# Halo logits of a differential attention: plain fp32 products in four column groups instead of three fp32r products over zero-padded queries

**Trace summary.** One profiled execution on the slowest core, in us unless ns is written; L12 is line 12 of the kernel. 1 busy time (PEld: TensorE's weight loads), 2 busy tenths in 40 slices (PEclk: granted clock), 3 DMA queues, 4 the chain that ended last, 5 costly groups with the idle time before them and its releaser, 6 DMA issues.

```text
span 629.2 us, 10892 instructions; the slowest of 8 cores (626.3 to 629.2 us)
## 1 busy us (share of the span) xinstructions
PE 602.2 (96%) x4318; PEld 553.4 (88%) x4318; DVE 277.6 (44%) x574; ACT 232.0 (37%) x507; POOL 191.5 (30%) x186
## 2 busy tenths in 40 slices
PE   4799999999999999999999999999999899999996
PEld 5799897889999888889999888988899899999995
DVE  3875304444673166677600011256542225444544
ACT  4643133443222165665611111121523125444445
POOL 0000082222040577677640400121100211445542
PEclk9999999999999999999999999999999999999999
DMA  8862136000020131121001231887779999999000
GB/s 249 260 218 68 69 119 216 34 34 34 1 68 1 73 135 34 34 67 35 2 30 39 87 115 67 221 329 232 206 229 328 327 314 339 348 307 342 39 1 34
DMA packets 25729, 89.48 MB, mean 142 GB/s; under 512 B 2968, under 2 KB 3992, under 8 KB 25680
## 3 DMA queue, kind: packets, MB, share of 16 engines
q1 hardware_dynamic: 25680, 88.80, 43.5%
HBM read 88.24 MB, written 0.54 MB: 141 GB/s over the span
## 4 chain that ended last, share of the span: by engine, by line
PE 82%; DVE 9%; ACT 3%; DMA 3%; issue 2%; SPq 0%; ACTq 0%; DVEq 0%
PE ps L1481 26%; PE ps L430 15%; PE ps L432 15%; PE ps L431 15%; DMA conv<-in_conv 2%; PE ps L1584 1%; PE ps L1738 1%; PE ps L1594 1%; DVE xr L1365 1%; DVE xr L1390 1%; PE ps L1759 1%; PE ps L1490 1%; PE ps L1685 1%; PE ps L1659 1%; DMA xr<-in_x 1%
## 5 line engine op out<-in xcount | busy, mean ns | idle before, releaser
L430 PE MATMUL ps<-W,hT 128*128 128x256 f32 x368 | 107.2, 291 | 2.7 <-ACT v_plain L866 2.3
L432 PE MATMUL ps<-W,hT 128*128 128x256 f32 x368 | 104.5, 284 | 0.0
L431 PE MATMUL ps<-W,hT 128*128 128x256 f32 x368 | 104.5, 284 | 0.0
L765 POOL TENSOR_SCALAR W<-raw 128x1024 fp32r<-128x1024 f32 x20 | 21.5, 1074 | 188.5 <-PE ps L432 188.5
L430 PE MATMUL ps<-hT,W 128*128 128x512 f32 x192 | 77.0, 401 | 0.0
L432 PE MATMUL ps<-hT,W 128*128 128x512 f32 x192 | 76.1, 396 | 0.0
L431 PE MATMUL ps<-hT,W 128*128 128x512 f32 x192 | 76.0, 396 | 0.0
L430 PEld LDWEIGHTS ps<-W,hT 128*128 128x128 f32 x368 | 70.3, 191 | 4.5 <-ACT v_plain L866 2.7
L431 PEld LDWEIGHTS ps<-W,hT 128*128 128x128 f32 x368 | 70.0, 190 | 0.4 <-issue 0.2
L432 PEld LDWEIGHTS ps<-W,hT 128*128 128x128 f32 x368 | 69.9, 190 | 0.0
L1481 PEld LDWEIGHTS ps<-h_own,raw 128*128 128x128 f32 x480 | 56.2, 190 | 2.6 <-issue 2.3
(11 more groups left out here) (270 smaller groups left out, 1209.4 us busy)
## 6 DMA issues: line engine op xcount, KB each, us to landing
raw<-in_weights SPq DMA_DIRECT2D x82, 512.0 KB, 8.0
raw_w<-in_weights SPq DMA_DIRECT2D x35, 512.0 KB, 13.3
raw_k<-in_weights SPq DMA_DIRECT2D x23, 512.0 KB, 15.0
xr<-in_x SPq DMA_DIRECT2D x8, 512.0 KB, 9.5
raw_a<-in_weights SPq DMA_DIRECT2D x8, 512.0 KB, 16.2
da_bias<-bias_rows SPq DMA_DIRECT2D x4, 448.0 KB, 9.3
raw_v<-in_weights SPq DMA_DIRECT2D x2, 512.0 KB, 16.5
sb_mask_raw<-in_sb_masks SPq DMA_DIRECT2D x1, 580.0 KB, 5.9
```

Source lines behind the costliest of these rows:

```text
L430: eng.matmul(out, a_hi, b_hi, start=start, stop=False, skip_group_check=True)
L431: eng.matmul(out, a_hi, b_lo, start=False, stop=False, skip_group_check=True)
L432: return eng.matmul(out, a_lo, b_hi, start=False, stop=stop, skip_group_check=True)
L765: return pool.tensor_scalar(out_ap, in_ap, 1.0, 0.0, ALU.mult, ALU.add)
```

**Starting point.**

- time, median of 3 runs (lowest to highest): 632.18 us (631.92 to 686.36)
- the profiled execution's own time: 631.94 us
- its span, slowest core (all cores): 629.2 us (626.3 to 629.2)
- mean granted clock of TensorE, by core: 0.995 to 1.000
- TensorE (PE) busy, share of the span: 602.2 us, 96%
- VectorE (DVE) busy: 277.6 us, 44%
- ScalarE (ACT) busy: 232.0 us, 37%
- GpSimd (POOL) busy: 191.5 us, 30%
- the chain that ended last, by engine: PE 82%, DVE 9%, ACT 3%, DMA 3%, issue 2%

**Computes.**

```python
def diff_attention_mixer(q, k, v, lam, onorm_w, rel_bias, lam_init):
    ...                                     # 4 heads, 2 maps a head, 64 features a map
    logits = jnp.einsum('bhmqd,bhmkd->bhmqk', qb, kh) * DA_DH ** -0.5 + bias
    logits = jnp.where(dist >= 0, logits, -jnp.inf)
    p = jax.nn.softmax(logits, axis=-1)
    w = p[:, :, 0] - lam_full * p[:, :, 1]
    return jnp.einsum('bhqk,bhkd->bhqd', w, vh)

def conv_glu_ffn(h, w_up, conv_w, conv_b, w_down):
    u = h @ w_up
    up = jnp.pad(u, ((0, 0), (CONV_W - 1, 0), (0, 0)))     # CONV_W = 3
    u = conv_b + sum(up[:, j:j + s] * conv_w[j] for j in range(CONV_W))
    ...
# x -> RMSNorm -> one input projection -> three mixers (this is the third) -> gates, out -> MLP -> RMSNorm
```

**Patch.** The queries of the halo are no longer padded to 128 columns and no longer split: a head has 32 columns, of which four (2 maps x 2 rows) are filled, in plain fp32. Each head's product goes to its own 32 partitions of the PSUM tile, so the four heads use four column groups of TensorE's array; the two parts of the keys are two products that add up. A plain fp32 matmul is recorded as two matmul records in the profile, an fp32r one as a single record. Bias, exponent and scaling of the halo run on 128 partitions instead of 16. A matmul with a selection matrix ("pick", 128x8) replaces each of the eight transposes and adds the two maps on the way, so ScalarE's copy gives the final weights and VectorE's sum is gone. GpSimd zeroes 128x896 of the bias more and a smaller query tile, and the queue that loads the bias rows waits for it.

```diff
-          (6, ("da_logits", 0, 1)), (4, ("da_exp", 0)), (6, ("da_halo", 1)), (10, ("da_comb", 0)), (3, ("da_halo_put",)),
-          (9, ("da_turn", 0))]
+          (6, ("da_logits", 0, 1)), (4, ("da_exp", 0)), (6, ("da_halo", 1)), (10, ("da_comb", 0)), (12, ("da_turn", 0))]
...
-        hq = sb(region_a, "da_hq", [P, HEADS, 2, P], F32R)
+        hq = sb(region_a, "da_hq", [P, HEADS, HALO_ROWS])            # HALO_ROWS = 32
-        bias_h = sb(region_a, "da_bias_h", [16, S])
+        bias_h = sb(region_a, "da_bias_h", [P, S])
-        lgh = sb(region_a, "da_lgh", [16, S])
+        lgh = sb(region_a, "da_lgh", [P, S])
...
+                    sp.wait_ge(s["zeroed"], 4)
                     for r in range(4):
...
-                        sp.dma_start(bias_h[HEADS * r:HEADS * (r + 1), P:S], src).then_inc(s["halo_in"], 16)
+                        sp.dma_start(bias_h[r:r + (HEADS - 1) * HALO_ROWS + 1:HALO_ROWS, P:S], src).then_inc(s["halo_in"], 16)
...
-                    pool.memset(f32(hq[:]), 0.0).then_inc(s["zeroed"], 1)
+                    pool.memset(hq[:], 0.0)
+                    pool.memset(bias_h[:, P:S], 0.0).then_inc(s["zeroed"], 1)
...
-                    act.activation(flat(tp[:]), bank(7)[:, 0:NT * 16], ACT.Copy).then_inc(s["halo_copied"], 1)
+                    act.activation(flat(wf[:]), bank(7)[:, 0:NT * 8], ACT.Copy).then_inc(s["halo_copied"], 1)
...
-                    for h in range(2):
-                        rows, cols = slice(DH * h, DH * (h + 1)), slice(8 * h + u, 8 * h + u + 5, 4)
-                        lo = dve.scalar_tensor_tensor(out=hq[rows, u, 1, cols], in0=ps_g[rows, 0:HALO], scalar=QK_SCALE,
-                                                      in1=f32(hq[rows, u, 0, cols]), op0=ALU.mult, op1=ALU.subtract)
...
-                elif kind == "da_halo_put":
-                    dve.wait_ge(s["halo_copied"], 1)
-                    dve.tensor_tensor(wf[:], tp[:, :, 0:8], tp[:, :, 8:16], ALU.add).then_inc(s["halo_sum"], 1)
...
-                        for u in range(HEADS):
-                            mm = product(pe, T0[:, cols], hq[:, u, 0], hq[:, u, 1], keys(u)[:, 0, cols], keys(u)[:, 1, cols],
-                                         u == 0, u == HEADS - 1)
+                        for part in range(2):
+                            for u in range(HEADS):
+                                rows = slice(HALO_ROWS * u, HALO_ROWS * (u + 1))
+                                mm = pe.matmul(T0[rows, cols], hq[:, u], f32(keys(u)[:, part, cols]), start=part == 0, stop=part == 1,
+                                               skip_group_check=True)
...
-                        mm = pe.transpose(bank(7)[:, 16 * i:16 * (i + 1)], lgh[:, P * i:P * (i + 1)], ident[0:16, 0:16])
+                        mm = pe.matmul(bank(7)[:, 8 * i:8 * (i + 1)], lgh[:, P * i:P * (i + 1)], pick, start=True, stop=True,
+                                       skip_group_check=True)
```

More of the change, by code:

```diff
@@ L34 @@
 HALO = 2
+HALO_ROWS = 32
 NQ = P + HALO
@@ L460 @@
 row_ps row_ok rows_out lam_step flip_ps bias_own pad_ok lg_ps lg_ok mx_ok nm_ok p_ok comb_ok w_ready
-halo_turned halo_copied halo_sum halo_put da_turned wT_act wT_dve da_pv da_o
+halo_turned halo_copied halo_put da_turned wT_act wT_dve da_pv da_o
 sig_ok m_sum sq2_ok ss2_ok ln2_ok r2_ok h2_ok
@@ L490, in program @@
         eps, hg_onorm, da_onorm, neg_lam = (small[:, 2 * KT + i:2 * KT + 1 + i] for i in range(4))
-        sel = small[:, 2 * KT + 4:2 * KT + 6]
+        sel, pick = small[:, 2 * KT + 4:2 * KT + 6], small[:, 2 * KT + 6:2 * KT + 14]
         lam2 = small[:, 30:32]
@@ L498, in program @@
         half_mx = small[:, 49:53].rearrange("p (h i) -> p h i", h=2)
-        hmx, hnm, hsm, hrs, hsgn = (small[0:16, 41 + i:42 + i] for i in range(5))
+        hmx, hnm, hsm, hrs, hsgn = (small[:, 41 + i:42 + i] for i in range(5))
         tmp = sb(stay, "tmp", [P, 4, NQ])
@@ L552, in program @@
         da_q = sb(region_a, "da_q", [P, HEADS, 2, NQ], F32R)
-        hq = sb(region_a, "da_hq", [P, HEADS, 2, P], F32R)
+        hq = sb(region_a, "da_hq", [P, HEADS, HALO_ROWS])
         bias = sb(region_a, "da_bias", [P, 2, S])
-        bias_h = sb(region_a, "da_bias_h", [16, S])
+        bias_h = sb(region_a, "da_bias_h", [P, S])
         lg = sb(region_a, "da_lg", [P, 2, S])
-        lgh = sb(region_a, "da_lgh", [16, S])
+        lgh = sb(region_a, "da_lgh", [P, S])
         wT = sb(region_a, "da_wT", [P, NT, NQ])
-        tp = sb(region_a, "da_tp", [P, NT, 16])
         wf = sb(region_a, "da_wf", [P, NT, 8])
@@ L567, in program @@
         flip = lg[:, 0, HALF:HALF + P]
-        filler(region_a, "a_rest", 2 * KT * S - (2 * HEADS * NQ + HEADS * 2 * P + 6 * S + NT * NQ
-                                                 + NT * 16 + NT * 8 + 3 * KT * NQ + 2 * HEADS * NQ + HEADS * P + 2 * NQ))
+        filler(region_a, "a_rest", 2 * KT * S - (2 * HEADS * NQ + HEADS * HALO_ROWS + 6 * S + NT * NQ
+                                                 + NT * 8 + 3 * KT * NQ + 2 * HEADS * NQ + HEADS * P + 2 * NQ))
         filler(region_b, "v_kept", 2 * NT * 4 * P)
@@ L703, in _ @@
             load_x(0)
-            sp.dma_start(small[:, 0:2 * KT + 6], dram["small"]).then_inc(s["const_in"], 16)
+            sp.dma_start(small[:, 0:2 * KT + 14], dram["small"]).then_inc(s["const_in"], 16)
             load_unit(0)
@@ L826, in _ @@
                     pool.wait_ge(s["halo_in"], 16 * 5)
-                    pool.tensor_tensor(bias_h[:, P:S], bias_h[:, P:S], pad[0:16, P:S], ALU.add).then_inc(s["pad_ok"], 1)
+                    pool.tensor_tensor(bias_h[:, P:S], bias_h[:, P:S], pad[:, P:S], ALU.add).then_inc(s["pad_ok"], 1)
                     pool.wait_ge(s["bias_own"], 1)
@@ L833, in _ @@
                     if u == 0:
-                        pool.wait_ge(s["halo_sum"], 1)
+                        pool.wait_ge(s["halo_copied"], 1)
                     at_least(pool, s["da_pv"], u)
@@ L915, in evacuate @@
                         rows = slice(DH * h, DH * (h + 1))
-                        act.activation(hq[rows, u, 0, 8 * h + u:8 * h + u + 5:4], ps_g[rows, 0:HALO], ACT.Copy,
+                        act.activation(hq[rows, u, HALO * h:HALO * (h + 1)], ps_g[rows, 0:HALO], ACT.Copy,
                                        scale=QK_SCALE).then_inc(s["q_hi"], 1)
@@ L1180, in queries @@
                     dve.wait_ge(s["q_hi"], 8 + 2 * u + 2)
-                    dve.scalar_tensor_tensor(out=da_q[:, u, 1], in0=ps_g[:, 0:NQ], scalar=QK_SCALE, in1=f32(da_q[:, u, 0]),
-                                             op0=ALU.mult, op1=ALU.subtract)
-                    for h in range(2):
-                        rows, cols = slice(DH * h, DH * (h + 1)), slice(8 * h + u, 8 * h + u + 5, 4)
-                        lo = dve.scalar_tensor_tensor(out=hq[rows, u, 1, cols], in0=ps_g[rows, 0:HALO], scalar=QK_SCALE,
-                                                      in1=f32(hq[rows, u, 0, cols]), op0=ALU.mult, op1=ALU.subtract)
+                    lo = dve.scalar_tensor_tensor(out=da_q[:, u, 1], in0=ps_g[:, 0:NQ], scalar=QK_SCALE, in1=f32(da_q[:, u, 0]),
+                                                  op0=ALU.mult, op1=ALU.subtract)
                     lo.then_inc(s["evacuated"], 1)
@@ L1423, in _ @@
                     dve.wait_ge(s["pad_ok"], 1)
-                    dve.tensor_tensor_reduce(lgh[:], T0[0:16], bias_h[:], 1.0, 3 * CAUSAL, ALU.add, ALU.max,
+                    dve.tensor_tensor_reduce(lgh[:], T0[:], bias_h[:], 1.0, 3 * CAUSAL, ALU.add, ALU.max,
                                              hmx).then_inc(s["lg_ok"], 1)
@@ L1431, in _ @@
                     dve.wait_ge(s["lam_step"], 5)
-                    dve.scalar_tensor_tensor(out=hsgn, in0=sel[0:16, 1:2], scalar=neg_lam[0:16], in1=sel[0:16, 0:1],
+                    dve.scalar_tensor_tensor(out=hsgn, in0=sel[:, 1:2], scalar=neg_lam, in1=sel[:, 0:1],
                                              op0=ALU.mult, op1=ALU.add).then_inc(s["comb_ok"], 1)
@@ L1802, in host_constants @@
     sel = np.zeros((P, 2), np.float32)
-    sel[0:8, 0] = 1
-    sel[8:16, 1] = 1
+    pick = np.zeros((P, 2 * HEADS), np.float32)
+    for u in range(HEADS):
+        for h in range(2):
+            for i in range(HALO):
+                sel[HALO_ROWS * u + HALO * h + i, h] = 1
+                pick[HALO_ROWS * u + HALO * h + i, HEADS * i + u] = 1
     return {"ident": eye, "flip": np.ascontiguousarray(eye[::-1]), "sb_masks": np.ascontiguousarray(sb), "hot": hot,
-            "row_mask": row_mask, "hg_levels": level, "sel": sel}
+            "row_mask": row_mask, "hg_levels": level, "sel": np.concatenate([sel, pick], axis=1)}
 def col_tiles(w):
```

**Outcome.** About level: a run takes 0.29% less time than it did.

The changed kernel takes 631.28 us (median of 18 executions, 629.94 to 654.67) against 632.83 us before in the same series. The ratio is 0.9971, 95% interval 0.9962 to 0.998: 1.8 us faster (1.3 to 2.4). The profiled execution took 630.57 us, the spans of its cores are 625.4 to 628.7 us, and their mean granted clocks 0.995 to 0.998.

The account below looks back on a forecast made before the run. The prediction took TensorE as the bound where the change acts. It added 1.7 us for the halo logits and 0.8 us for the selection matrix to 632.2 us, giving 634.7 us, range 630.6 to 641.4.

Parts of the forecast that it names:

- TensorE is the bound there, and what is added or taken moves the end almost one to one: From the halo's logits to the eight transposes: TensorE, busy 96% of the span, has no gap, so its changes move the end.
- The step that failed: Halo logits: 16 fp32 products in program order, overlapping only between neighbouring heads, take 7.3 us, 1.7 us more than before.
- The way to the other side that was named: Halo logits: column groups run four at a time, 3.4 us and 0.8 us more replace 5.6 us; kernel ends at 630.8 us.
- The term of the selection matrix: Turning step: eight fp32 products with 8 moving columns take 1.4 us against 0.59 us for the transposes, 0.8 us more.
- VectorE's sum off the path: Beside the chain on TensorE: the work taken off VectorE, eight small subtractions and a sum, lies outside the chain.

**Why the prediction was wrong.**

- **"TensorE is the bound there, and what is added or taken moves the end almost one to one": right for the spans, not shown for the time.** TensorE has no gap between the halo logits and the next own logits. The halo logits take 2.0 us less there, the product behind them 0.2 us more and the selection matrix 1.1 us more, and the second head's own logits start 0.8 us earlier after the flip of the bias, a product just ahead of the halo logits (22.22 us, before 23.02 us). The cores' spans are 0.9 us shorter in the mean (the kernel before measured in another series). The time of the slowest core moved by more, 1.8 us.
- **The step that failed: matmuls start strictly in the program's order, hence only two records side by side and 7.3 us for the halo logits.** The prediction reasoned that the second record of a product must follow the first in its column group (32 columns of TensorE's array, which write 32 partitions of the output), and that the next head's product then waits behind it. The first half held: with all heads in one column group the 32 records took 13.85 us, one every 0.43 us. The second half did not: in the changed kernel they go through in eight rounds of four, 3.57 us, and with the calls of one column group put side by side in the program they took 3.61 us, so the order was never the limit. The Trainium skill bears on this twice: "TensorEngine Tiling (Array Packing)", section Key Properties, says that different tiles can load weights and multiply in parallel, and the rounds of four agree; "TensorE: Matmul & The Clock Gate", Part 3, says that matmuls are strictly first in, first out in start and end, and 3.61 us with the calls head by head does not fit that rule as a limit on program order.
- **The way to the other side that was named (four at a time, 3.4 us, an end at 630.8 us) is what happened on TensorE.** The halo logits cost 3.57 us. The prediction held this for the less likely case on an assumption that no row carried. The nearest row could not decide it: six products of the own logits in two row groups took 0.89 us, for which one after the other 1.4 us is an estimate at 0.23 us each, but their calls alternate between the groups and have one record each. That the executions of the ratio have a median of 630.8 us, as named, is partly luck: the three pieces above add up to 0.7 us, which from 632.2 us gives 631.5 us.
- **The term of the selection matrix was too small, and one term was left out.** Estimated at 1.4 us, eight products with the selection matrix measured 1.69 us, 1.10 us more than the transposes in place of 0.8 us. Eight fp32 products with 8 moving columns cost nearly what eight with 130 cost (1.79 us). The time goes with the loads of 128 weight columns: 16 of them here, which keep the weight loader busy without a break, and eight in eight transposes of 128x128, which took 0.87 us. The 0.20 us that the next full-width product loses stood in no term.
- **VectorE's sum off the path: right.** With the transposes, the sum, its step and its semaphore back beside the column groups the ratio was 0.9973, beside 0.9971 for the changed kernel. The eight small subtractions were not put back alone.

The main cause of the measured 1.8 us is the halo logits of four heads running in four column groups at a time, 3.57 us for 16 fp32 products in place of 5.6 us for 24 padded fp32r ones. With that part alone undone, the kernel is back at 632.72 us, level with 632.49 us before. The selection matrix gives half of it back on TensorE (1.10 us).

What stays open: the trace accounts for 0.8 us of the 1.8 us as TensorE's work. The time has three parts: the spans' mean over the cores, how far the slowest core lies above it, and the time beyond its span. For the kernel before, in another series, they are 628.3, 2.3 and 2.3 us; for the changed kernel 627.35, 1.6 and 1.9 us; with the column groups alone undone 629.1, 1.9 and 1.9 us. Undoing them thus costs 1.7 us of span, which answers to the 1.8 us on TensorE (2.0 less 0.2). But the last two parts stay about 0.8 us below the kernel before even then, which roughly sets off what the selection matrix costs. So, as far as these series show, that part of the gain does not come with the column groups; its cause was not found. A kernel with one more semaphore had 1.82 us beyond the span, so the dropped semaphore is not the reason.

**What to carry to other kernels.**

Small products with few weight columns, at most 32 each, can be put in column groups, one for each 32 partitions of the output: here four plain fp32 products took the time of one, and the order of the calls made a difference of 0.04 us in 3.6 us. That made fp32 cheaper than a padded split: a head's half of the keys takes two fp32 products, 1.72 us alone but a quarter of that, 0.43 us, with four heads side by side, against 0.70 us for three fp32r products (each worked out from the records' times). A product with few moving columns and 128 weight columns is not cheap in return: weigh it against a transpose, which took half as long here.

**What the runs showed of the hardware.**

- Four fp32 matmuls in four column groups run at the rate of one, at the full granted clock (1.00 over the 3.57 us), although each reads 128 partitions of 512 moving columns of its own.
- With the calls of one column group side by side in the program, the four groups still ran together (3.61 us), although the weight loads show that this order reached TensorE.
- The step back from 32-column products to 128-column ones cost 0.20 us, with the weight loader idle for 0.84 us; it cost the same behind a single column group (1.99 us for 16 records). Behind the own logits in two row groups the gates' projection loses as much (2.66 us for 22 records, 2.46 us behind the transposes).
- An fp32 product with 128 weight columns takes 0.21 us with 8 moving columns (1.69 us for eight) and 0.22 us with 130 (1.79 us for eight).
- The time beyond the slowest core's span varied between 1.74 and 2.89 us for one kernel on one chip, and between 1.76 and 1.91 us in 11 executions of the changed kernel; the effect read on TensorE was 0.8 us.
